# Two fixed experts share one block of 64 + 64 rows, and their weights are loaded ahead of the experts' order

### What does this kernel compute?

```python
g_sel = jnp.argmax(g_logits, axis=-1)
e_in = jnp.take_along_axis(e_logits, g_sel[:, None, None], axis=1)[:, 0]
top_v, top_i = lax.top_k(e_in, MOE_TOPK)                      # 2 of 8
gate = (p_g * jax.nn.softmax(top_v, axis=-1)).reshape(-1)
ids = (g_sel[:, None] * MOE_EXPERTS_PER_GROUP + top_i).reshape(-1)
...
    return (jax.nn.silu(xr @ w1[e]) * (xr @ w3[e])) @ w2[e]   # rows of expert e
...
out = jax.ops.segment_sum(y * w_row[:, None], seg, num_segments=N + 1)[:N]
```

### What does the change do?

Experts 0 and 1 become one block of a new kind `f`, 64 rows for each, so that there are 14 blocks where there were 15. All twelve weight slots of the two come first in the ring's order, w13 of both and then w2 of both, and in layer 1 all twelve are issued during the mixer's projection, where ten were. TensorE runs the fixed block's hidden values and output one after the other, with the placing between them; the next block's rows are gathered by the general table, since the table of expert 1's rows is no longer made.

```diff
-KINDS = "wwqpwpqwpwqwppq"
+KINDS = "fqpwpqwpwqwppq"
 FIXED = 2
-LANES = {"w": 1, "p": 2, "q": 4}
+LANES = {"f": FIXED, "w": 1, "p": 2, "q": 4}
...
-MOE_EARLY = [6, 10]
+MOE_EARLY = [6, 12]
...
# route: tensor_steps
-            pe.wait_ge(s["early"], 1)
+            pe.wait_ge(s["early"], FIXED)
             for k in range(KD):
...
             mm.then_inc(first_turned, 1)
-            pe.wait_ge(s["early"], FIXED)
-            for j in range(1, FIXED):
-                for b in range(4):
-                    mm = pe.matmul(early_toks[:, j:j + 1], A[:, 4 * j + b, :], self.C("tok")[:, b:b + 1],
-                                   start=(b == 0), stop=(b == 3))
-            mm.then_inc(s["early_made"], 1)
# route: vector_steps
-                dve.scalar_tensor_tensor(A[:, mine, :], c3("iota", 4), 1.0, wide(early_rank[:, mine, :], P), ALU.add, ALU.is_equal
-                                         ).then_inc(s["early"], 1)
+                dve.scalar_tensor_tensor(A[:, 0:4, HALF * j:HALF * j + HALF], c3("iota", 4)[:, :, 0:HALF], 1.0,
+                                         wide(early_rank[:, mine, :], HALF), ALU.add, ALU.is_equal).then_inc(s["early"], 1)
...
-            dve.wait_ge(s["early_made"], 1)
-            dve.tensor_copy(self.early_tok[:, 1:FIXED], early_toks[:, 1:FIXED]).then_inc(s["early_tok"], 1)
...
+            dve.wait_ge(first_turned, 1)
             do(dve.tensor_tensor(A, c3("iota", 8), wide(pm, P), ALU.is_equal))
# experts: the ring's order
-        first13, first2, n = [0] * N, [0] * N, 0
-        for i in range(N - 1):
+        first13, first2, n = [0] * N, [0] * N, 6 * FIXED
+        first2[0] = 4 * FIXED
+        for i in range(1, N - 1):
             first13[i] = n
             n += 4 * len(seq[i][1])
-            if i >= 1:
+            if i >= 2:
                 first2[i - 1] = n
...
# experts: SyncE
-                    if i == FIXED:
+                    if i == 1:
+                        for t in range(2):
+                            for j, e in enumerate(experts_of(0)):
+                                output_part(0, t, j, e)
                         sp.wait_ge(self.order_ready, 1)
...
# experts: GpSimd, the gathers
                 pool.wait_ge(self.rows_stored, 64)
-                pool.wait_ge(self.early_ready, 1)
+                pool.wait_ge(self.slots_ready, 1)
                 for i in range(1, N):
                     b = seq[i][0]
-                    if i == FIXED:
-                        pool.wait_ge(self.slots_ready, 1)
...
# experts: TensorE
                 route_tensor(pe)
-                for i in range(N - 1):
+                hidden(0, [0, 1, 2, 3])
+                place_tensor(pe)
+                aturn(0)
+                output(0)
+                turn(1)
+                for i in range(1, N - 1):
                     hidden(i, [0, 1])
                     turn(i + 1)
-                    if i >= 1:
+                    if i >= 2:
                         aturn(i - 1)
                     hidden(i, [2, 3])
-                    if i == 0:
-                        pe.wait_ge(s["kept0"], 2)
-                        place_tensor(pe)
-                    if i >= 1:
+                    if i >= 2:
                         output(i - 1)
```

More of the change, by code:

```diff
@@ L33 @@
 NG, EG = 4, 8
-KINDS = "wwqpwpqwpwqwppq"
+KINDS = "fqpwpqwpwqwppq"
 FIXED = 2
-LANES = {"w": 1, "p": 2, "q": 4}
+LANES = {"f": FIXED, "w": 1, "p": 2, "q": 4}
 WIDE, PAIRS, QUADS = (KINDS.count(kind) for kind in "wpq")
 HALF, QUARTER = P // 2, P // 4
[L39 to L42, removed]
+FIRST_HALF = FIXED + WIDE
+FIRST_QUARTER = FIRST_HALF + 2 * PAIRS
+assert FIRST_QUARTER + 4 * QUADS == NE and FIXED * HALF == P
+MAIN = 1 + WIDE + PAIRS + QUADS
 OVF = 16
@@ L47 @@
 MOE_ORDER = [[8, 9, 10, 11, 12, 2, 7, 0, 1, 3, 4, 5, 6, 13], list(range(MOE_RING))]
-MOE_EARLY = [6, 10]
-assert KINDS[:FIXED] == "ww" and max(MOE_EARLY) <= 4 * FIXED + 2
+MOE_EARLY = [6, 12]
+assert KINDS[0] == "f" and max(MOE_EARLY) <= 6 * FIXED
 NEG = -30000.0
@@ L1864, in early_experts @@
         for n in range(MOE_EARLY[layer]):
[L1865 to L1868, removed]
+            name, part = ("w13", n // FIXED) if n < 4 * FIXED else ("w2", n // FIXED - 4)
+            src = self.ins[name][layer, n % FIXED, :, part * MOE_SLOT:(part + 1) * MOE_SLOT]
             sp.dma_start(self.expert_slot(layer, n), src).then_inc(self.expert_loaded[n], 16)
@@ L2695, in route @@
         top = self.total - 128 - 8
-        self.early_tok = self.cols(top, FIXED).bitcast(U32)
         self.spread_tmp = self.cols(top - 512, L)
@@ L2709, in route @@
         s = {n: self.sem("route_" + n) for n in ["lg", "turned", "kept", "stored", "e", "ex", "oh", "rank", "ab", "tok",
-                                                 "order", "slots", "early", "early_made", "halves", "halves_kept", "early_tok",
+                                                 "order", "slots", "early", "halves", "halves_kept",
                                                  "place_made", "placed"]}
         self.order_ready, self.slots_ready, self.rows_stored = s["order"], s["slots"], s["stored"]
-        self.early_ready, self.place_made, self.placed = s["early_tok"], s["place_made"], s["placed"]
+        self.place_made, self.placed = s["place_made"], s["placed"]
         self.places = [(self.slot_rows[:, 0, :], 4), (self.slot_rows[:, 1, :], 6),
@@ L2717, in route @@
         logits, ranks, counts = small[:, 0:144], small[:, 160:288], self.bank[6][:, 0:32]
-        toks, early_toks = small[:, 320:320 + BLOCKS], self.bank[4][:, 0:FIXED]
+        toks = small[:, 320:320 + BLOCKS]
         c3 = lambda n, a: self.C(n).rearrange("p (a b) -> p a b", a=1).to_broadcast([P, a, COL[n][1]])
@@ L2861, in vector_steps @@
             dve.tensor_scalar(x1, pf, float(FIRST_QUARTER), float(QUARTER), ALU.min, ALU.mult)
-            do(dve.tensor_scalar(x2, pf, float(FIRST_HALF), float(HALF), ALU.min, ALU.mult))
+            do(dve.tensor_scalar(x2, pf, float(FIRST_HALF), float(FIXED), ALU.min, ALU.max))
+            do(dve.tensor_scalar(x2, x2, float(FIXED), float(HALF), ALU.subtract, ALU.mult))
             do(dve.scalar_tensor_tensor(bf, pf, float(QUARTER), x1, ALU.mult, ALU.add))
@@ L2866, in vector_steps @@
             do(dve.tensor_scalar(x2, pf, FIRST_HALF - 0.5, float(HALF), ALU.is_lt, ALU.mult))
+            do(dve.scalar_tensor_tensor(x2, pf, FIXED - 0.5, x2, ALU.is_gt, ALU.mult))
             do(dve.scalar_tensor_tensor(cf, x1, float(QUARTER), x2, ALU.add, ALU.add))
@@ L2871, in vector_steps @@
             do(dve.scalar_tensor_tensor(o2, kf, 2 * P + 0.5, o2, ALU.is_gt, ALU.add))
+            do(dve.scalar_tensor_tensor(o2, kf, 3 * P + 0.5, o2, ALU.is_gt, ALU.add))
             do(dve.tensor_tensor_scan(e2, self.C("ones")[:, 0:32], o2, 0.0, ALU.mult, ALU.add))
@@ L2888, in vector_steps @@
             do(dve.tensor_reduce(moved, t8, AX.X, ALU.add))
-            dve.tensor_scalar(p1, where, WIDE * P - 0.5, float(HALF), ALU.is_lt, ALU.mult)
-            do(dve.tensor_scalar(p2, where, (WIDE + PAIRS) * P - 0.5, float(QUARTER), ALU.is_lt, ALU.mult))
+            do(dve.tensor_scalar(p1, where, (1 + WIDE) * P - 0.5, float(HALF), ALU.is_lt, ALU.mult))
+            dve.scalar_tensor_tensor(p1, where, P - 0.5, p1, ALU.is_gt, ALU.mult)
+            do(dve.tensor_scalar(p2, where, (1 + WIDE + PAIRS) * P - 0.5, float(QUARTER), ALU.is_lt, ALU.mult))
             do(dve.tensor_tensor(p1, p1, p2, ALU.add))
@@ L2931, in experts @@
             nth_of_kind, lanes = KINDS[:i].count(kind), LANES[kind]
-            block0, rank0 = {"w": (0, 0), "p": (WIDE, FIRST_HALF), "q": (WIDE + PAIRS, FIRST_QUARTER)}[kind]
+            block0, rank0 = {"f": (0, 0), "w": (1, FIXED), "p": (1 + WIDE, FIRST_HALF),
+                              "q": (1 + WIDE + PAIRS, FIRST_QUARTER)}[kind]
             rank0 += lanes * nth_of_kind
@@ L3002, in experts_of @@
                 def experts_of(i):
-                    if i < FIXED:
-                        return [i]
+                    if i == 0:
+                        return list(range(FIXED))
                     return [sp.value_load(self.order[0:1, r:r + 1], min_val=0, max_val=NE - 1) for r in seq[i][1]]
@@ L3015, in _ @@
                                 hidden_part(i, q, j, e)
-                    if 1 <= i < N:
+                    if 2 <= i < N:
                         ex = experts_of(i - 1)
@@ L3044, in _ @@
                 pool.wait_ge(self.rows_stored, 64)
-                pool.wait_ge(self.early_ready, 1)
+                pool.wait_ge(self.slots_ready, 1)
                 for i in range(1, N):
                     b = seq[i][0]
-                    if i == FIXED:
-                        pool.wait_ge(self.slots_ready, 1)
                     if i >= 2:
                         pool.wait_ge(s["turned"], i - 1)
-                    at = self.early_tok[:, b:b + 1] if i < FIXED else self.slot_tok[:, b:b + 1]
+                    at = self.slot_tok[:, b:b + 1]
```

(17 more changed lines are left out.)

### What does the profiler show before the change?

How to read it: one execution, slowest core, us unless ns; L and a number is a source line. 1 busy time by engine, 2 the same in 40 slices (tenths; PEclk the granted TensorE clock), 3 DMA queues, 4 the chain that set the end, 5 groups by cost and what they waited for, 6 DMA issues and landing times. The chain is left out here.

```text
span 2920.5 us, 36592 instructions
## 1 busy us (share of the span) xinstructions
PE 2729.9 (93%) x14042; PEld 1755.0 (60%) x14042; DVE 1463.3 (50%) x2848; ACT 634.0 (22%) x1354; POOL 159.2 (5%) x181
## 2 busy tenths in 40 slices
PE   6999899999999999889999899999799989899998
PEld 4888778889478888767635233333587545333332
DVE  4767567677356775365524233334545633233334
ACT  3132355555311110012421000000213421000000
POOL 0000222222000000000100000000000000000000
PEclk8999999999999999999999999999899999999999
DMA  6111554420222222222637999999323448999998
GB/s 263 58 58 66 173 174 154 145 88 16 94 80 87 87 87 85 75 74 73 231 120 291 412 417 418 417 418 413 106 73 106 128 188 308 418 418 418 417 418 352
DMA packets 112982, 614.91 MB, mean 211 GB/s; under 512 B 13008, under 2 KB 13472, under 8 KB 63008
## 3 DMA queue, kind: packets, MB, share of 16 engines
q1 hardware_dynamic: 102240, 576.68, 51.4%
q0 software_dynamic: 9120, 31.49, 3.1%
q10 hardware_dynamic: 1440, 4.29, 0.4%
HBM read 603.89 MB, written 8.51 MB: 210 GB/s over the span
## 5 line engine op out<-in xcount | busy, mean ns | idle before, releaser
L3086 PE MATMUL bank<-arena 128*32 128x512 f32 (+2 forms) x2048 | 431.2, 602 | 17.3 <-DMA arena<-in_w 16.4
L470 PE MATMUL bank<-arena 128*128 128x256 f32 x1776 | 412.4, 386 | 25.5 <-ACT arena L438 9.7
L470 PEld LDWEIGHTS bank<-arena 128*128 128x128 f32 x1776 | 340.4, 193 | 96.0 <-issue 29.7
L3086 PEld LDWEIGHTS bank<-arena 128*32 128x32 f32 (+2 forms) x2048 | 148.6, 134 | 272.7 <-issue 271.7
L3110 PE MATMUL bank<-arena 128*32 128x512 f32 (+2 forms) x1024 | 229.2, 651 | 28.6 <-DMA arena<-in_w 28.6
L3124 PE MATMUL bank<-arena 128*128 128x512 f32 x480 | 235.2, 613 | 5.6 <-DVE arena L3240 1.8
L3254 DVE SCALAR_TENSOR_TENSOR arena<-bank,arena 128x512 f32<-128x512 f32 x240 | 180.3, 751 | 82.5 <-PE bank L3124 69.7
L259 PE MATMUL bank<-arena 128*128 128x512 f32 (+1 forms) x608 | 210.0, 502 | 0.9 <-PEq L2548 0.9
L3110 PEld LDWEIGHTS bank<-arena 128*32 128x32 f32 (+2 forms) x1024 | 78.2, 142 | 175.7 <-issue 175.5
L3124 PEld LDWEIGHTS bank<-arena 128*128 128x128 f32 x480 | 76.5, 188 | 161.7 <-DVE arena L3254 96.5
L259 PEld LDWEIGHTS bank<-arena 128*128 128x128 f32 x608 | 114.9, 189 | 92.5 <-issue 85.4
(11 more groups left out here) (485 smaller groups left out, 3983.9 us busy)
## 6 DMA issues: line engine op xcount, KB each, us to landing
arena<-in_w SPq DMA_DIRECT2D x384, 1024.0 KB, 20.6
arena<-in_dense SPq DMA_DIRECT2D x308, 512.0 KB, 4.3
arena<-core_rows POOLq DMA_DIRECT2D x48, 256.0 KB, 5.6
arena<-in_xT SPq DMA_DIRECT2D x2, 2048.0 KB, 12.5
token_rows<-arena ACTq DMA_DIRECT2D x8, 512.0 KB, 4.9
gdn_gate<-arena POOLq DMA_DIRECT2D x8, 256.0 KB, 2.7
arena<-gdn_gate SPq DMA_DIRECT2D x1, 2048.0 KB, 8.0
arena<-band_bias POOLq DMA_DIRECT2D x2, 1024.0 KB, 6.2
```

Source lines behind the costliest of these rows:

```text
L470: mm = pe.matmul(out, w[:, k, :], x[:, k, :], start=(k == 0), stop=(k == K1 - 1))
L3086: mm = pe.matmul(self.bank[2 + t][part, :], xT[i % 2][:, 2 * q + k, part], w[j][:, k, t, :], start=(q == 0 and k == 0), stop=(q == 3 and k ...
```

### How fast was the old version?

| | before |
|---|---|
| median of 3 runs | 2922.97 us (2918.75 to 2926.78) |
| profiled execution, its own time | 2922.48 us |
| its span | 2920.5 us, mean granted TensorE clock 0.97 |
| TensorE matmuls busy (PE) | 2729.9 us, 93% |
| TensorE weight loads (PEld) | 1755.0 us, 60% |
| VectorE busy | 1463.3 us, 50% |
| ScalarE busy | 634.0 us, 22% |
| GpSimd busy | 159.2 us, 5% |
| DMA queue q1 (weights among them) | 576.68 MB, 51.4% of 16 engines' span |
| HBM | 603.89 MB read, 8.51 MB written |

### What was expected?

Weight transfers at 418 GB/s were taken to bound both expert layers. About 24 of 41 us lacking at their starts, plus 2 us from dropped gathers, gave 2923 - 26 = 2897 us, range 2880 to 2912 in 8 cases of 10.

### What happened to the run time?

The kernel now needs 1.0% less time.

The changed kernel took 2893.57 us (median of 4 runs, 2887.54 to 2899.06) against 2920.99 us beside it: 27.4 us less, ratio 0.9896, 95% interval 0.9879 to 0.9912. By the ratios it is 30.4 and 28.6 us, so the two sets agree.

A forecast was written before the change was run, and what follows sets the result against it.

The forecast's parts named there:

- That work taken from TensorE is worth nothing by itself: In both expert layers, where weight transfers set the end, less TensorE work alone was claimed to gain nothing.
- The block that frees its slots in half the time, and the gather that is hidden: Start of each expert layer: first block frees eight slots in a wide one's four; 9.8 us gather wait hidden.
- Two more slots ahead of the order in each layer, 2.5 us each: Start of each expert layer: two more 1 MB slots cross before the order, part of the 24 us.
- 24 of 41 us filled: Start of both expert layers: about 24 us of the transfers' lack against 418 GB/s would be filled.
- The 41 us: Two 73 us slices, at 291 and 308 GB/s, lack 22 and 19 us against 418.
- the two rows of 6.9 us that were read as halves of wide blocks: Layer start: TensorE spends two halves of 6.9 us on wide blocks, freeing two slots a half.
- The two gathers less: Each expert layer drops one gather, 2 us gained in all.
- A spare block: Layer's end, if expert 0 or 1 exceeds 64 rows: 36 us more, 2933 us; slower overall 0.08.

The follow-up runs named there:

- second set of runs: Changed kernel again without edit, on the experiments' chip, against the kernel before: 2890.92 against 2922.43 us, ratio 0.9902.

### Why was the prediction right?

The prediction was 2897 us and a gain of 26 us, since transfers of weights set the end of both expert layers and the change lets them flow earlier. Measured were 2893.6 us, 27.4 us less than before, and 31.5 us less in a second set of runs.

**The main cause: transfers of weights that stand less at the start of each layer.** Once they flow they move 418 GB/s; the time that they lose against that is called lack here. In the 80 us behind the moment at which the experts' order is known, it fell from 15.9 to 5.0 us in the first expert layer and from 15.2 to 4.4 in the second. Beyond the first 100 us of a layer it is 0.4 us or less in both kernels. When the fixed block's eight slots were made free 14 us later, by computing its hidden values twice, the kernel took 2915.6 us: 24.7 us of the gain were lost, with 25.3 us more of standing transfers. That run added TensorE work too, so the same was asked of work put elsewhere: scatter matmuls doubled amid the layers, 36 us more of TensorE's time by the trace, cost 15.6 us, and in the trace transfers stood 13.8 us more there while TensorE was busy. So TensorE's time is not paid for as such, and the block less that it works counts, if at all, through the slots that it frees sooner. A run with more matmuls at the start of the layers and the slots freed as early as before was not made.

**That work taken from TensorE is worth nothing by itself** held only as far as the ring reaches. Where 6 us of matmuls were added at three places of a layer, the ring of fourteen slots ran full behind some of them (347 and 334 GB/s where the changed kernel has 416 and 417). The step should have said: nothing, until the ring is full.

**The block that frees its slots in half the time, and the gather that is hidden** were right. Delaying the slots cost 24.7 us, as told above. Turning the second block's rows ahead of the first output, so that TensorE waits 6.2 us for the gather with four slots unused, cost about 13 us, with 14.0 us of standing transfers; some 5 us of the delay came from a lower granted clock after the wait, 0.73 and not 1.00 during the output.

**Two more slots ahead of the order in each layer, 2.5 us each**, so 10 us, was right: in the first layer the lack ahead of the order fell from 8.8 to 3.8 us, and in the second two loads fewer are left behind the order. With ten slots ahead and not twelve the kernel took 2895.9 us, only 5.0 us more (the intervals of the two kernels overlap), and from the order to the last load the layers grew by 1.6 and 2.9 us. The rest was offset: between the order and its first load SyncE spends 3.0 us on reading the numbers of the next four experts (1552.1 to 1555.1 us), and the two moved loads, which need no number, went out in that time. In the changed kernel these 3 us are still lost in each layer.

**The size: 24 of 41 us filled.** The sum came out near, 26 us for 27.4 and 31.5, but not term by term. The 41 us were read from two slices of 73 us, which hold some of the stage before and the wait for the order, too, and the slices after the change lack nearly as much (135 and 94 of 418 GB/s in slices of 72.4 us, 23 and 16 us). Over the 100 us from each layer's first load the lack was 24.7 and 12.5 us before and 9.0 and 1.6 us after, so 26.6 us were filled; 5.0 us came from the two loads moved ahead of the second layer's order and 2.5 us from the gathers. These terms make 34 us, the stretches from a layer's first load to its last became 32.4 us shorter, and the prediction had 26. That it came so near to the first median is in part luck. The step that was coarse is the reading of a loss from slices wider than the stage that it lies in. (Of the two rows of 6.9 us that were read as halves of wide blocks, the second is a whole output; it frees two slots all the same.)

**The two gathers less** were put at 2 us; the traces show 1.05 MB less on their queue, 2.5 us at 418 GB/s. Two windows of 20 us of the kernel before, one with a gather issued in it (1640 to 1660 us) and one without (1620 to 1640), moved 417 and 419 GB/s, so a gather takes its bytes from the weights. The Trainium skill says so on its page "DMA: Bandwidth & Descriptors", section "Issuing engines are not separate DMA queues": transfers run on the same 16 engines and interleave, whichever engine started them; the trace agrees, since the rate of both together stays level.

**A spare block** for over 64 rows of expert 0 or 1, 36 us, did not come: the transfers of weights are 384 of 1 MB before and after, which is twice 32 experts of six slots.

The level of 418 GB/s itself bears on what can still be gained. The Trainium skill's page "HBM Reference", section "Specifications (TRN2)", gives about 358 GB/s as a core's share and about 425 for a core that streams alone; the traces here, of one core, hold 417 to 418 over slices of 72 us, nearer to the second figure.

### What carries over to other kernels?

Where a ring of buffers feeds a stage that is bound by transfers, count the time in which the transfers stand, from the moment at which the next load is known to the moment at which the rate is level, in windows of 10 us or less that begin at the same event in both kernels. What is worth changing there is when the consumer frees its slots: order the work so that slots come free first and waits for other things come behind; fewer matmuls alone were not what paid here. Look, too, at what the issuing engine does between knowing and issuing: here it read four numbers for 3 us, and loads that need no number could go out in that time. Work off the transfers' path is free only as far as the ring's depth bridges it, so test it by adding work, at the start and amid the stage.

### What was not expected of the hardware?

Two fused halves cost TensorE hardly more than one wide block: 64 matmul records of 128x512 onto 64 columns took 13.98 us, and 32 onto 128 columns 2 x 6.88 us (each matmul in float32 leaves two records). That is why eight slots come free in the time of four. And the same stretch of untouched code, the 1529 us ahead of the first expert layer, came 7.4 us later in one of two profiled executions of the same kernel (1535.6 and 1528.2 us), a quarter of the gain; the stretches from the first to the last load of a layer repeated within 0.6 us.
